# Another order of loads and norms in the first steps of an encoder layer on eight cores

### What is the reference?

```python
mod = jax.nn.silu(c) @ w_mod + b_mod          # c: (2, 1024), w_mod: (1024, 6 * 1024)
shift1, scale1, gate1, shift2, scale2, gate2 = jnp.split(mod, 6, axis=-1)
hmix = rms_norm(x, g_norm1) * (1.0 + scale1) + shift1      # x: (2, 8192, 1024)
proj = hmix @ w_in
q_a, k_a, v_a, q_m, k_m, v_m, o_m, gates = jnp.split(proj, IN_SPLITS, axis=-1)
att = rms_norm(banded_attention(q_a, k_a, v_a, sink), g_attn_out)    # |t - s| <= 128
q_m, k_m = split(silu(centred_dwconv(concat(q_m, k_m), conv_w, conv_b)))   # width 3
h_fwd = mlstm_chunkwise(q_m, k_m, v_m, i_f, f_f)                     # chunks of 128
h_bwd = flip(mlstm_chunkwise(flip(q_m), flip(k_m), flip(v_m), flip(i_b), flip(f_b)))
h_m = sigmoid(o_m) * rms_norm(h_fwd + h_bwd, g_mlstm_out)
x = x + gate1 * (concat(att, h_m) @ w_out)
# adaLN, SwiGLU feed-forward network of width 2816 with gated residual, final RMSNorm
```

### What does the change do?

The row of c is loaded once (4 KB) instead of 128 times over, goes through silu as one row, and TensorE spreads it over the partitions with a column of ones. The edges become tile 4, of which 32 rows are loaded, scaled and transposed; the halo tiles become numbers 33 and 34, loaded in steps 5 and 6 and transposed in step 7, and the two masks become 24 columns in one constant tile and two flags. The first loads are issued in another order, constants that are used later come later, and further x tiles wait for the loads of the weights of `v` and `k`. Step 0 makes its four values, then its keys, with the norms of tiles 5 to 8 between them. From there each norm has keys of its own in the list (`n1` square and 1/rms, `n2` scaling) and each tile has an engine that scales it. In steps 1 to 3 the transposes for the next step come in the later quarters of a step. The late `w_mod` loads and their columns start one step later.

```diff
+EDGE, HALO = 4, (33, 34)
+ON_ACT, ON_DVE = (4, 5, 7, 9, 10, 11, 16, 33, 34), (6, 8)
+
+
+def normed(S, i):
+
+    if S < 4:
+        return {1: [[11], [12, 13], [14], [15]], 2: [[16, 17], [18], [19], [20]], 3: [[21, 22], [23], [24], [25]]}[S][i]
+    if S == 6:
+        return [[34, 35], [36], [37], [38, 39]][i]
+    return [g for g in [10 + 4 * S + i if S < 6 else 12 + 4 * S + i] if g < NG]
+
+
+def with_norms(order):
+    L = []
+    for key in order:
+        L.append(key)
+        if key[0] == "v" and key[1]:
+            for g in normed(*key[1:]):
+                L.append(("n1", g))
+                if g in ON_ACT:
+                    L.append(("n2", g))
+    return L
+
+
 def order_a():
-    L = [("xt", 0, i) for i in range(4)]
-    for i in range(4):
-        L += [("v", 0, i), ("xt", 1, i)]
-    L += [("hx", i) for i in range(4)] + [("k", 0, i) for i in range(4)]
+    L = [("xt", 0, i) for i in range(4)] + [("hx", 0)] + [("v", 0, i) for i in range(4)]
+    L += [("n1", 5), ("k", 0, 0), ("n2", 5), ("n1", 6), ("k", 0, 1), ("n1", 7), ("n2", 6), ("k", 0, 2), ("n2", 7), ("n1", 8),
+          ("n2", 8), ("xt", 1, 0), ("xt", 1, 1), ("k", 0, 3), ("xt", 1, 2), ("xt", 1, 3), ("n1", 9), ("n2", 9), ("n1", 10), ("n2", 10)]
     for S in range(1, 12):
         for i in range(4):
-            L += [("xt", S + 1, i), ("v", S, i)] + lagged(S, i) + [("k", S, i)]
+            ts = [i] if S > 3 else [(), (), (0, 1), (2, 3)][i] if S < 3 else [(), (0, 1), (2,), (3,)][i]
+            xts = [("xt", S + 1, t) for t in ts]
+            if S > 3:
+                L += xts + [("v", S, i)] + lagged(S, i) + [("k", S, i)]
+            else:
+                L += [("v", S, i)] + lagged(S, i) + xts + [("k", S, i)]
+            if S == 7 and i == 0:
+                L += [("hx", 1), ("hx", 2)]
...
+    L = with_norms(L)
...
-    crow = din("crow", [128, D])
+    crow = din("crow", [1, D])
...
             def hx(key):
-                b = open_(ev, key).bitcast(F16)[:, 0:768].rearrange("p (a b) -> p a b", a=2)
                 if i == 0:
-                    pe.wait_ge(s_xs, 11)
-                for a in range(2):
-                    for t in range(3):
-                        kc = 2 * i + a
-                        ins = pe.transpose(out=b[:, a, t * 128:(t + 1) * 128], in_=xs_ring[t][:, kc * 128:(kc + 1) * 128],
-                                           identity=ident_h)
+                    b = open_(ev, key).bitcast(F16)[:, 0:256].rearrange("p (a b) -> p a b", a=8)
+                    pe.wait_ge(s_xs, EDGE + 1)
+                    for kc in range(8):
+                        ins = pe.transpose(out=b[:, kc, :], in_=xs_ring[EDGE][0:32, kc * 128:(kc + 1) * 128],
+                                           identity=ident_h[0:32, 0:32])
+                else:
+                    b = open_(ev, key).bitcast(F16).rearrange("p (a b) -> p a b", a=4)
+                    pe.wait_ge(s_xs, HALO[1] + 1)
+                    for a in range(4):
+                        for t in range(2):
+                            kc = 4 * (i - 1) + a
+                            ins = pe.transpose(out=b[:, a, t * 128:(t + 1) * 128], in_=xs_ring[HALO[t] % 8][:, kc * 128:(kc + 1) * 128],
+                                               identity=ident_h)
                 ins.then_inc(s_mm["hx"], 1)
...
+            pe.wait_ge(s_ini, 1)
+            pe.wait_ge(s_silc, 1)
+            for half in range(2):
+                ins = pe.matmul(pairs[0][:, half, :], lhsT=one1, rhs=scrow[0:1, half * 512:half * 512 + 512], start=True, stop=True)
+            ins.then_inc(s_mm["hx"], 1)
...
-            for p in range(4):
+            act.wait_ge(s_ini, 2)
+            act.activation(out=st_ring[7][:, 3:4], in_=mhalf[:, 0:1], func=AF.Silu)
+            for p in (1, 3):
                 act.dma_start(out=wp_ring[p], in_=w_mod1[p]).then_inc(s_wp[p], 16)
             act.wait_ge(s_crow, 16)
-            act.activation(out=scrow, in_=scrow, func=AF.Silu).then_inc(s_silc, 1)
+            act.activation(out=scrow[0:1, :], in_=scrow[0:1, :], func=AF.Silu).then_inc(s_silc, 1)
+            act.wait_ge(s_mm["hx"], 1)
+            act.copy(out=scrow.rearrange("p (a b) -> p a b", a=2), in_=pairs[0]).then_inc(s_silc, 1)
...
-            for g in range(8):
+            for g in range(5):
                 square(g)
-                if g >= 5:
-                    scale(g - 1)
-            scale(7)
-            act.wait_ge(s_const, 16 * 4)
-            act.activation(out=esink, in_=esink, func=AF.Exp).then_inc(s_silc, 1)
-            def hx(key):
-                square(12 + key[1])
-                scale(12 + key[1])
+            scale(EDGE)
+            act.wait_ge(s_const, 32)
...
+                dve.wait_ge(s_mm["hx"], i + 2)
+                if i == 0:
+                    b = singles[ev.slot[key]].bitcast(F16)[:, 0:256].rearrange("p (a b) -> p a b", a=8)
+                    for kc in range(8):
+                        ins = dve.tensor_scalar(out=halo_c[:, kc, :], in0=b[:, kc, 0:24], scalar1=modc[:, 8 + kc:9 + kc],
+                                                scalar2=modc[:, kc:kc + 1], op0=ALU.mult, op1=ALU.add)
+                    ins.then_inc(s_rd["hx"], 1)
+                    dve.wait_ge(s_rd["hx"], 1)
+                    dve.tensor_tensor(out=halo_c, in0=halo_c, in1=bc(emask.unsqueeze(1), [128, 8, 24]), op=ALU.mult).then_inc(s_halo, 1)
+                    dve.wait_ge(s_halo, 1)
+                    edge(0)
+                    return
+                b = singles[ev.slot[key]].bitcast(F16).rearrange("p (a b) -> p a b", a=4)
+                for a in range(4):
+                    kc = 4 * (i - 1) + a
                     ins = dve.tensor_scalar(out=hTh[:, kc, :], in0=b[:, a, :], scalar1=modc[:, 8 + kc:9 + kc], scalar2=modc[:, kc:kc + 1],
                                             op0=ALU.mult, op1=ALU.add)
                 ins.then_inc(s_rd["hx"], 1)
-                if i == 3:
-                    dve.wait_ge(s_rd["hx"], 4)
-                    dve.tensor_tensor(out=halo_c, in0=hTh[:, :, 256:280], in1=bc(hm_t[:, 256:280].unsqueeze(1), [128, 8, 24]),
-                                      op=ALU.mult).then_inc(s_halo, 1)
-                    dve.wait_ge(s_halo, 1)
-                    edge(0)
-                    edge(1)
+
+            def n2(key):
+                g = key[1]
+                if g in ON_DVE:
+                    dve.wait_ge(s_rs, 2 * g + 2)
+                    dve.wait_ge(s_xs, g)
+                    dve.tensor_scalar(out=xs_ring[g % 8], in0=x_ring[x_slot[g]], scalar1=st_ring[g % 8][:, 2:3], scalar2=None,
+                                      op0=ALU.mult).then_inc(s_xs, 1)
 
             def xt(key):
                 S, i = key[1:]
@@ -1347,16 +1413,13 @@
                     ins = dve.tensor_scalar(out=hT_of(S)[:, kc, 1:513], in0=b[:, a, :], scalar1=modc[:, 8 + kc:9 + kc],
                                             scalar2=modc[:, kc:kc + 1], op0=ALU.mult, op1=ALU.add)
                 ins.then_inc(s_rd["xt"], 1)
-                c = 16 + 3 * (S - 1) + i
-                if S >= 1 and i < 3 and c < 48:
+                c = 16 + 3 * (S - 2) + i
+                if S >= 2 and i < 3 and c < 48:
...
-                if i == 3:
-                    if S >= 2:
-                        edge(S)
-                    if S == 8:
-                        dve.tensor_tensor(out=hTh, in0=hTh, in1=bc(hm_t.unsqueeze(1), [128, 8, 384]), op=ALU.mult).then_inc(s_halo, 1)
+                if i == 3 and S:
+                    edge(S)
...
+                for t, e in enumerate((0, 17)):
+                    dve.tensor_scalar(out=kaT[:, e * 128:(e + 1) * 128], in0=b[:, 0, t * 128:(t + 1) * 128], scalar1=fl[:, 9 + t:10 + t],
+                                      scalar2=None, op0=ALU.mult)
+                    ins = dve.tensor_scalar(out=vaa[:, e, :, 0:64], in0=b[:, 1, t * 128:(t + 1) * 128].rearrange("p (h d) -> p h d", h=2),
+                                            scalar1=fl[:, 9 + t:10 + t], scalar2=None, op0=ALU.mult)
+                ins.then_inc(s_rd["kvh"], 1)
...
-                if 4 <= g < 16:
+                if g in ON_ACT + ON_DVE:
                     return
-                if g == 16:
-                    pool.wait_ge(s_xs, 16)
+                if g and g - 1 in ON_ACT + ON_DVE:
+                    pool.wait_ge(s_xs, g)
                 pool.tensor_scalar(out=xs_ring[g % 8], in0=x_ring[x_slot[g]], scalar1=st[:, 2:3], scalar2=None, op0=ALU.mult).then_inc(s_xs, 1)
...
-            pool.wait_ge(s_gemv, 8)
+            for g in range(3):
+                norm(g)
+            pool.wait_ge(s_gemv, 10)
             pool.dma_start(out=Wv, in_=w_v).then_inc(s_w["v"], 16)
-            for g in range(4):
-                norm(g)
+            norm(3)
+            norm(EDGE)
             pool.wait_ge(s_gemv, 14)
             pool.dma_start(out=Wk, in_=w_k).then_inc(s_w["k"], 16)
-            for g in range(4, 8):
-                norm(g)
-
-            def hx(key):
```

(112 more changed lines are left out.)

77 lines of the change are left out of this document (33 added, 44 removed).

### What does the profiler show before the change?

The page is one execution under the profiler, slowest core; times in us unless marked ns, Lnnn a source line. Parts: engine busy times, 40 slices in busy tenths (PEclk is TensorE's granted clock), DMA queues, the critical chain, the costliest instruction groups (busy, mean ns, idle before and its releaser), DMA issues.

```text
span 1311.7 us, 26796 instructions; the slowest of 8 cores (1304.3 to 1311.7 us)
## 1 busy us (share of the span) xinstructions
PE 1092.8 (83%) x9376; PEld 810.0 (62%) x9376; DVE 638.2 (49%) x1241; ACT 573.1 (44%) x1147; POOL 427.3 (33%) x434
## 2 busy tenths in 40 slices
PE   0259978898988688787648788899999999999996
PEld 0147867787665455454445555677686867768683
DVE  3437777987563445446647766332232322222231
ACT  2267666767555465555545656312131312212120
POOL 1525766776533101100134444113031212313102
PEclk9989989999999899899869999999999999999999
DMA  9864885452599767623687885501010100101000
GB/s 290 228 241 146 221 228 179 161 176 67 116 139 153 119 154 119 140 63 128 171 290 217 278 287 162 206 4 65 1 65 1 65 33 33 65 1 65 1 34 32
DMA packets 47266, 168.78 MB, mean 129 GB/s; under 512 B 5280, under 2 KB 13088, under 8 KB 44192
## 3 DMA queue, kind: packets, MB, share of 16 engines
q1 hardware_dynamic: 40656, 126.81, 28.8%
q0 software_dynamic: 4752, 24.53, 13.4%
q10 hardware_dynamic: 1728, 15.73, 3.8%
HBM read 162.06 MB, written 46.82 MB: 159 GB/s over the span
## 4 chain that ended last, share of the span: by engine, by line
PE 58%; DMA 14%; issue 8%; DVE 8%; ACT 7%; POOL 3%; SPq 1%; ACTq 0%; DVEq 0%; POOLq 0%
PE psum L930 23%; PE psum L952 12%; PE psum L626 5%; DMA x<-xp 4%; DMA x_s<-xb 3%; PE psum L880 2%; PE psum L714 2%; PE psum L606 2%; PE psum L701 2%; DVE cv L1378 2%; PE psum L609 2%; POOL xs L1787 2%; DMA m_t<-m 2%; DMA qT_s<-qT_own 2%; ACT xs L976 1%
## 5 line engine op out<-in xcount | busy, mean ns | idle before, releaser
L930 PE MATMUL psum<-hfT,Wfi 128*128 128x256 bf16 x2816 | 311.2, 273 | 3.1 <-DVE hfT L1691 3.1
L930 PEld LDWEIGHTS psum<-hfT,Wfi 128*128 128x128 bf16 x2816 | 274.9, 98 | 36.8 <-issue 3.8
L1727 DVE TENSOR_TENSOR gu<-psum,sg 128x256 bf16<-128x256 f32 x176 | 73.9, 424 | 208.1 <-ACT sg L1290 206.6
L1290 ACT ACTIVATE sg<-psum 128x256 f32<-128x256 f32 x176 | 66.4, 382 | 238.5 <-PE psum L930 237.8
L1787 POOL TENSOR_SCALAR xs<-x,st 128x1024 f16<-128x1024 f32 x55 | 158.4, 2880 | 9.8 <-POOL st L1781 9.8
L952 PE MATMUL psum<-Wfo,gu 128*128 128x512 bf16 x704 | 153.3, 379 | 0.0
L626 PE MATMUL psum<-hT,Wk 128*128 128x258 bf16 x1024 | 128.3, 280 | 9.3 <-DVE cv L1381 6.9
L952 PEld LDWEIGHTS psum<-Wfo,gu 128*128 128x128 bf16 x704 | 68.9, 98 | 81.3
L626 PEld LDWEIGHTS psum<-hT,Wk 128*128 128x128 bf16 x1024 | 99.8, 100 | 25.1 <-issue 10.1
L1938 POOL TENSOR_TENSOR xb<-tt,xb 128x1024 f32<-128x1024 f32 x12 | 28.2, 2350 | 226.5 <-DVE tt L1750 226.5
L592 PE MATMUL psum<-ident_h,xs 128*128 128x128 f16 x512 | 42.7, 232 | 70.1 <-POOL xs L1787 50.5
(11 more groups left out here) (245 smaller groups left out, 1827.1 us busy)
## 6 DMA issues: line engine op xcount, KB each, us to landing
x<-xp SPq DMA_DIRECT2D x67, 512.0 KB, 4.9
wm<-w_mod SPq DMA_DIRECT2D x32, 512.0 KB, 4.4
wfi_s<-w_fi POOLq DMA_DIRECT2D x16, 704.0 KB, 16.5
Wfi<-wfi_s ACTq DMA_DIRECT2D x8, 1408.0 KB, 9.1
xb<-xp SPq DMA_DIRECT2D x16, 512.0 KB, 5.9
out<-oo SPq DMA_DIRECT2D x16, 512.0 KB, 2.9
x_s<-xb SPq DMA_DIRECT2D x13, 512.0 KB, 5.8
Wfo<-wfo_s SPq DMA_DIRECT2D x2, 2816.0 KB, 18.8
```

The source lines that it names most:

```text
L930: ins = pe.matmul(banks[m % 4][:, half * 256:(half + 1) * 256], lhsT=Wfi[kc][:, c0:c0 + 128], rhs=hfT_ring[gi % 2][:, kc, :], start=(kc == ...
L1290: act.activation(out=sg_ring[m % 3], in_=banks[m % 4][:, 0:256], func=AF.Silu).then_inc(s_sg, 1)
L1727: dve.tensor_tensor(out=gu[f], in0=banks[m % 4][:, 256:512], in1=sg_ring[m % 3], op=ALU.mult).then_inc(s_gu, 1)
```

### How fast was the old version?

| | us |
|---|---|
| median of 3 timed runs | 1320.09 |
| the profiled execution's own time | 1313.28 |
| span of the slowest core in it (core 1) | 1311.7 |
| spans of the 8 cores | 1304.3 to 1311.7 |
| TensorE busy | 1092.8 (83%) |
| VectorE busy | 638.2 (49%) |
| ScalarE busy | 573.1 (44%) |
| GpSimd busy | 427.3 (33%) |

### What was expected?

DMA engines were taken as the limit up to 50 us, not after, with TensorE waiting in the first 100 us. Minus 25 for step 1's earlier start and 3 given back summed to minus 22: 1298 us, range 1284 to 1313.

### What happened to the run time?

Run time went up by 1.3%.

The changed kernel takes 1334.49 us (median of 5 runs) where the kernel before takes 1321.08 us (median of 5): the ratio is 1.0132 with a 95% interval of [1.0106, 1.0157]. It is slower, by 13.4 us by the medians and by 14 to 21 us by the interval. The profiled execution took 1336.68 us, with a span of 1335.2 us on the slowest core, core 0.

The account below looks back on a forecast made before the run.

Parts of the forecast that it names:

- First values at about 51 us: Step 0: the first values still need about 13.5 MB, at 281 GB/s; the copies, masks and late constants saved bring 4 to 5 us.
- Step 1 earlier by 25 us: Start of step 1: keys no longer wait for halo tiles and step 1's transposes; regular work begins near 78 us, not 102.88.
- Some is given back in steps 1 to 3: Steps 1 to 3: 15 norms in 12 quarters and own-weight loads meeting x loads earlier cost 3 us together.
- The halo work only moves to steps 5 to 7: Steps 5 to 7: the halo work moves there; no cost was put down for it.
- Later steps keep the shift: Steps after the start: they follow the same list and keep the time won; no further gain or loss.
- Slower if x loads starve steps 1 to 3: Steps 1 to 3: tiles arrive late in every quarter, late DMA work lines up worse; about 1325 us, slower given chance 0.05.

### Why was the prediction wrong?

The kernel was forecast at 1298 us and took 1334.5, slower than before instead of faster. The main cause: the change won time in step 0 by putting work off, and the steps that got the work had no room for it. The lead was 18.5 us when step 1 began; steps 6 and 7, which got the two halo tiles, gave back 19.0, and steps 1 and 2, which got norms that step 0 had done and a new order, gave back 14.2. The first of the two is shown, the second only in part. With the halo tiles put back in step 0, steps 6 and 7 took 42.8 us, against 60.6 in the changed kernel and 41.6 before the change.

- *First values at about 51 us.* They came at 49.0 on the profiled core, 7.1 us earlier than before where 4 to 5 were forecast. The mechanism was right, fewer bytes ahead of them at the same rate; the sum of the bytes was too large. The loads it names add up to 12.3 MB by the sizes in the trace, not 13.5, and 12.4 MB at 286 GB/s were moved up to the first transposes at 43.5 us.
- *Step 1 earlier by 25 us.* The values of step 1 came 18.5 us earlier (median of the cores), from 104.1 to 85.5 us. The mechanism was right, that keys need not wait for halo tiles and for the transposes of step 1; the size was 6 us too large. From the first values to those of step 1 it took 32.9 us on the profiled core, not 27, as TensorE stood 8.2 us for the last norm of step 1's tiles and 3.7 for VectorE to empty their transposes.
- *Some is given back in steps 1 to 3, about 3 us, by GpSimd's 15 norms in 12 quarters and by the loads of the own weights.* This step failed, in size and in its cause. 14.2 us were lost in steps 1 and 2, and with three quarters of GpSimd's scaling left out of them 13.3 still were. With ScalarE also rid of two whole norms the loss was 9.4: such a norm squares the tile, waits for GpSimd's 1/rms and scales, and as ScalarE works in order, the convolution of the next keys waits behind it (5.4 us after its keys were there at the start of step 2), and TensorE behind the convolution (3.95 us). Throughput was counted, engine by engine; a part of what cost was latency in one engine's order. The forecast set 57 us of GpSimd's work against 54 us for the 12 quarters, but these took 57.0 us before (104.1 to 161.1 us), and GpSimd scales 13 of the 15 tiles, so even its own count showed no lack there. Leaving out VectorE's modulation columns of these steps as well took the loss to 6.3, though by then the lead at step 1 was 1.6 us smaller, so little of that is sure. An even spread of transposes and norms made it worse (1340 to 1344 us). What the remaining 6 us are stays open: the order that these steps had before the change, each transpose ahead of its values, was not tried again, and the clock, 0.91 in this stretch against 1.00 before, has a part. Waits for loads, the other cause named, played none in steps 1 and 2.
- *The halo work only moves to steps 5 to 7, at no cost.* This is the step that turned the sign. Two norms, and two of the eight slots for scaled tiles held from the norm to step 7, cost 19.0 us there, where TensorE had been busy 36.5 of 40 us. A cost of nothing was put down without a reason. Putting the halo tiles back into step 0 cost 6.4 us at the start and 2.1 more in steps 1 and 2, and took 17.8 us off steps 6 and 7; the time fell to a ratio of 1.0069 from 1.0132. How much of the 17.8 is the slots and how much ScalarE's whole norm was not separated.
- *Later steps keep the shift.* Right up to step 14, and it is why the loss stayed too: 12.6 us behind at step 8, 12.7 at step 14. With the halo tiles back in step 0, ScalarE rid of the two norms, and part of GpSimd's scaling and six of VectorE's columns left out, a lead of 9.8 us at step 8 was 13.1 at step 14, and the kernel took 1309.9 us, a ratio of 0.9949 [0.9920, 0.9978]. Behind step 14 about 6 us of any lead are gone from the profiles, 13.1 to 7.3 there and 12.7 behind to 19.1 in the changed kernel; whether that is a loss or a fast execution in the profile of before is open.
- *Slower if x loads starve steps 1 to 3.* The way in which it did end slower was another one: waits for x were 3.7 us between 82 and 157 us, all of them behind step 2.

### What carries over to other kernels?

An idle start is a good place for work that is needed once: what is won at the start by moving such work into the steady part is lost again there, and more than that where the steady part is full (here 18.5 us won and 33.2 given back in four steps), so price it in the steps that get it. Price it by the order of each engine and not by its busy share: one operation that waits for another engine, put ahead of the work that the critical engine waits for, costs about its whole round trip, here 4 to 6 us for two scalings of 1.15 us. And a buffer that is held longer takes slots from the stream that shares its ring: ScalarE waited 3.40 us for one here.

### What did the hardware show that I had not expected?

The same scaling of a tile took very different times by engine. The groups of the scaled tiles, changed kernel, 60 to 140 us (ns least, median, most; first and last start):

```profile
L1853 POOL TENSOR_SCALAR xs<-x,st x9: 2846/2849/3828, 93.8 to 138.8; 128x1024 f16<-128x1024 f32 x9
L1023 ACT ACTIVATE xs<-x,st x6: 1147/1148/1150, 61.6 to 114.1; 128x1024 f16<-128x1024 f32 x6
L1402 DVE TENSOR_SCALAR xs<-x,st x2: 743/748/753, 66.1 to 71.1; 128x1024 f16<-128x1024 f32 x2
```

GpSimd needs 3.8 times as long as VectorE (2849 against 748 ns). The Trainium skill, page "GPSIMD Engine Reference", section "Engine selection", calls one-input elementwise work on GpSimd roughly line-rate; the trace differs, at least for this form with its change of type, and the measurement decides. And yet the engine with the slowest operation was not the limit: with three quarters of it gone in steps 1 and 2, the lead there grew by 1 us.
